# Hybrid decoder step: high and low weight parts interleaved word by word, products that run from the last column to the first

## The chip, the cores and the metric

The kernel runs on one core of one Trainium2 chip. The metric is the device time of one execution in microseconds. Three runs of the kernel before gave 1304.06, 1305.18 and 1305.57 us; the median is 1305.18 us.

## The reference

Two layers of a decoder step, over 256 prompt tokens and 8 sample tokens with the same weights (264 tokens in all, D = 1024, FFN width 2816), in float32. Cut to what matters:

```
h = x + 0.5 * swiglu_ffn(rms_norm(x), w_gate_up1, w_down1)
p = rms_norm(h) @ w_in                       # attention q,k,v | delta q,k,v | z | beta | alpha | two gates
A = sliding_window_attention(...) @ w_attn_o
B = gated_delta_net(...) @ w_dn_o
h = h + (sigmoid(gate_a) * A + sigmoid(gate_d) * B) @ w_out
y = h + 0.5 * swiglu_ffn(rms_norm(h), w_gate_up2, w_down2)
```

Nearly all of the arithmetic is in the products with the weight matrices.

## The kernel before

All activations stand transposed: features on the 128 partitions, the 264 tokens along the free dimension, so one tile is 128 x 264. The weights are the stationary operand. The host lays them out as a stream of units; a unit is 16 tiles of 128 x 128 float32 words (1 MB), and a layer has 96 units: 22 for gate and up of the first FFN, 12 for its down projection, 1 for beta and alpha, 19 for `w_in`, 4 for the branch projections, 4 for `w_out`, 22 and 12 for the second FFN.

TensorE multiplies float32r words, which keep fewer bits than float32. So each weight and each activation is split in two parts: high (the value cast to float32r) and low (what is left over, again float32r). A product of a weight tile with an activation tile is three matmuls into the same PSUM region: high x high, high x low, low x high. That is `product`, L331 to L336. Each matmul loads its weights anew (LDWEIGHTS, PEld in the profile) while the matmul before it runs.

A unit passes through a ring of three slots:

- SyncE's queue brings it from HBM into a slot of `raw` (L2404, L2406), once both split passes of the unit that stood there are done.
- ScalarE (ACT) casts it to the high part, `split_head` (L306 to L310): `whi<-raw`. It waits until TensorE is done with the slot.
- VectorE (DVE) subtracts for the low part, `split_tail` (L312 to L316): `wlo<-raw,whi`. In the FFN stages it does a unit in one pass of 2048 columns (1536 for the last third of a down pair), in the mixing stage in two halves of 1024 (`split_half`).
- TensorE waits for the low part (`wait_unit`) and runs the unit's products, which signal that the slot is free.

ACT and DVE do this beside their other work: the gate nonlinearities (L456 to L519), residuals and norms (L387 to L406), and in the mixing stage (`pe_mix`, `act_mix`, `dve_mix`) the convolution, attention and delta rule, whose small steps are written by hand into the slots between the tiles of `w_in`. The order of the instructions on each engine is that of the program; semaphores tie the engines together. At the start, the first two units are split in halves, so that TensorE can begin early (L2444 to L2457, L2507 to L2521).

The helper `slot` (L259) picks tiles `lo` to `hi` of slot `r` in any of the three buffers. `raw`, `whi` and `wlo` each have 3 x 16 x 128 words a partition (L233 to L235), and in each the 128 words of a tile are adjacent. The moving operands are tiles of `xh`/`xl` (scaled input of the FFNs and of `w_in`), `hh`/`hl` (the gated hidden tiles), `oah`/`oal`, `odh`/`odl` (branch outputs) and `mixh`/`mixl`; each tile has 264 adjacent words. An output is the first 264 words of a PSUM bank of 512.

Besides the products TensorE runs small matmuls and transposes of the mixing stage, which don't use `product`: the triangular solve (L1018, L1087, L1106), predictions from the state (L1663) and others.

Of the kernel before, what the change touches and what calls it, by code (L numbers as in the profile page):

```python
# [7 lines left out]
F32 = mybir.dt.float32  # L8
F32R = mybir.dt.float32r
ACT = mybir.ActivationFunctionType  # L10
ALU = mybir.AluOpType
AX = mybir.AxisListType

P = 128
# [8 lines left out]
KT = D_MODEL // P  # L23
FT = D_FF // P
UT = 16
RING = 3
AHEAD = 2
W_IN_TILES = 38
# [11 lines left out]
UNITS = U_D2 + 12  # L40
assert UNITS == 96 and UNITS % RING == 0
STREAM = DEPTH * UNITS + AHEAD
D_LAST = 2 * FT - 2 * UT


def used_tiles(u):
# [4 lines left out]
    for d in (U_D1, U_D2):  # L51
        if d <= u < d + 12 and (u - d) % 3 == 2:
            return D_LAST
    return UT

# [162 lines left out]
def build(nc, stream, xT, params, consts, outs, ins, plan):  # L218

    ctx = ExitStack()  # L220
    with ctx:
# [4 lines left out]
        def place(name, cols, dt=F32, at=None):  # L226
            off = top[0] if at is None else at
            t = nc.alloc_sbuf_tensor_at(name, [P, cols], dt, offset=base0 + 4 * off)
            if at is None:
                top[0] += -(-cols // 8) * 8  # L230
            return t

        raw = place("raw", RING * UT * P)  # L233
        whi = place("whi", RING * UT * P, F32R)
        wlo = place("wlo", RING * UT * P, F32R)  # L235
        x = place("x", KT * N)
        xh, xl = place("xh", KT * N, F32R), place("xl", KT * N, F32R)
        con = place("con", NCON)
# [19 lines left out]

        def slot(t, r, lo=0, hi=UT):  # L259
            return t[:, (r * UT + lo) * P:(r * UT + hi) * P]  # L260


        def sig(name, per_layer, before=0):
# [3 lines left out]
        w_head = sig("w_head", UNITS)  # L267
# [7 lines left out]
        first_head = ctx.enter_context(nc.semaphore("first_head"))  # L275
        second_head = ctx.enter_context(nc.semaphore("second_head"))
# [28 lines left out]
        def split_head(L, u, r, use):  # L305

            nc.scalar.wait_ge(w_loaded[r], L * (16 * UNITS // RING) + (use * 16 + 16))
            nc.scalar.wait_ge(w_used.sem, w_used.at(L, u - 2))
            n = used_tiles(u) if isinstance(u, int) else UT
            nc.scalar.copy(slot(whi, r, 0, n), slot(raw, r, 0, n)).then_inc(w_head.sem, 1)  # L310

        def split_tail(L, u, r, lo, hi):  # L312

            nc.vector.wait_ge(w_head.sem, w_head.at(L, u + 1))
            return nc.vector.tensor_tensor(slot(wlo, r, lo, hi), slot(raw, r, lo, hi),  # L315
                                           slot(whi, r, lo, hi).bitcast(F32), ALU.subtract)  # L316

        def split_whole(L, u, r):

# [8 lines left out]
            else:  # L328
                split_tail(L, u, u % RING, 0, mid)

        def product(out, r, t, mh, ml, start, stop, m=P):  # L331

            wh, wl = slot(whi, r, t, t + 1)[:, 0:m], slot(wlo, r, t, t + 1)[:, 0:m]
            nc.tensor.matmul(out, wh, mh, start=start, stop=False)  # L334
            nc.tensor.matmul(out, wh, ml, start=False, stop=False)  # L335
            return nc.tensor.matmul(out, wl, mh, start=False, stop=stop)  # L336
# [2101 lines left out]
        @block.scalar  # L2438
        def _(act):
            act.dma_start(par_all[:, :], params).then_inc(par_in, 16)  # L2440
            for n in (1, 3):
                act.dma_start(x[:, 2 * n * N:2 * (n + 1) * N], xT[:, 2 * n * N:2 * (n + 1) * N]).then_inc(x_in[n], 16)
            act.wait_ge(first_loaded, 16)
            nc.scalar.copy(slot(whi, 0, 0, KT), slot(raw, 0, 0, KT)).then_inc(first_head, 1)  # L2444
            act.wait_ge(par_in, 16)
            for m in range(KT):
                if m % 2 == 0:
                    act.wait_ge(x_in[m // 2], 16)
                nc.scalar.activation(tile_of(xh, m), tile_of(x, m), ACT.Copy,
                                     scale=par_all[:, C_N1 + m:C_N1 + m + 1]).then_inc(xh_done.sem, 1)  # L2450
            act.wait_ge(w_loaded[0], 16)
            nc.scalar.copy(slot(whi, 0, KT, UT), slot(raw, 0, KT, UT)).then_inc(w_head.sem, 1)
            act.wait_ge(w_loaded[1], 16)
            nc.scalar.copy(slot(whi, 1, 0, KT), slot(raw, 1, 0, KT)).then_inc(second_head, 1)
            nc.scalar.copy(slot(whi, 1, KT, UT), slot(raw, 1, KT, UT)).then_inc(w_head.sem, 1)
            act.wait_ge(w_loaded[2], 16)
            nc.scalar.copy(slot(whi, 2), slot(raw, 2)).then_inc(w_head.sem, 1)  # L2457
            for m in range(KT):
                if m == 2:
                    split_head(0, RING, 0, 1)  # L2460
                if m >= 2:
                    act.wait_ge(acc_done.sem, m - 1)
                nc.scalar.activation(tile_of(sq, m % 2), tile_of(x, m), ACT.Square).then_inc(sq_done.sem, 1)
            split_head(0, RING + 1, 1, 1)
            for L in range(DEPTH):
                for s in (a_ba, a_conv, a_dn, a_at, a_sd, a_gate, a_ad):
                    s.layer()
                act.wait_ge(par_ready.sem, par_ready.at(L, 1))
                act_gate_up(L, 0)
                if L == 0:  # L2470
                    act.dma_start(con[:, K_LE:NCON], consts[:, K_LE:NCON]).then_inc(consts_in, 16)
                act_loads(L)
                act_down(L, 0)
                act_mix(L)
                act_out_done(L)
                act_gate_up(L, 1)
                act_down(L, 1)
# [13 lines left out]
        @block.vector  # L2491
        def _(dve):
            nc.vector.memset(acc[:, :], 0.0).then_inc(acc_clear.sem, 1)
            nc.vector.memset(small[:, :], 0.0).then_inc(ready0, 1)
            nc.vector.memset(bt[:, :], 0.0).then_inc(ready0, 1)
            nc.vector.memset(avar[:, :], 1.0).then_inc(ready0, 1)
            nc.vector.memset(prod[:, :], 0.0).then_inc(ready0, 1)
            nc.vector.memset(qsq[:, :], 0.0).then_inc(ready0, 1)
            nc.vector.sem_inc(win_free.sem, 2)
            nc.vector.memset(var[:, :], 1.0).then_inc(ready0, 1)  # L2500
            nc.vector.memset(rst[:, :], 1.0).then_inc(ready0, 1)
            nc.vector.memset(rs[:, :], 1.0).then_inc(ready0, 1)
            nc.vector.sem_inc(glu_free.sem, RING)
            nc.vector.sem_inc(h_ready.sem, RING)
            nc.vector.sem_inc(x_done.sem, KT)
            dve.wait_ge(first_head, 1)
            nc.vector.tensor_tensor(slot(wlo, 0, 0, KT), slot(raw, 0, 0, KT), slot(whi, 0, 0, KT).bitcast(F32),  # L2507
                                    ALU.subtract).then_inc(first_tail, 1)
            dve.wait_ge(par_in, 16)
            for m in range(KT):  # L2510
                if m % 2 == 0:
                    dve.wait_ge(x_in[m // 2], 16)
                dve.wait_ge(xh_done.sem, m + 1)
                nc.vector.scalar_tensor_tensor(out=tile_of(xl, m), in0=tile_of(x, m), scalar=par_all[:, C_N1 + m:C_N1 + m + 1],  # L2514
                                               in1=tile_of(xh, m).bitcast(F32), op0=ALU.mult,
                                               op1=ALU.subtract).then_inc(xl_done.sem, 1)
            split_tail(0, 0, 0, KT, UT).then_inc(w_tail.sem, 1)
            dve.wait_ge(second_head, 1)
            nc.vector.tensor_tensor(slot(wlo, 1, 0, KT), slot(raw, 1, 0, KT), slot(whi, 1, 0, KT).bitcast(F32),
                                    ALU.subtract).then_inc(second_tail, 1)  # L2520
            split_tail(0, 1, 1, KT, UT).then_inc(w_tail.sem, 1)  # L2521
            split_whole(0, 2, 2)
            dve.wait_ge(acc_clear.sem, 1)
            for m in range(KT):
                if m:
                    dve.wait_ge(acc_done.sem, m)
                dve.wait_ge(sq_done.sem, m + 1)
                nc.vector.tensor_tensor(acc[:, :], acc[:, :], tile_of(sq, m % 2), ALU.add).then_inc(acc_done.sem, 1)
            dve.wait_ge(ones_in, 16)
            for L in range(DEPTH):  # L2530
                for s in (v_ba, v_conv, v_dn, v_at, v_sd, v_gate, v_ad):
                    s.layer()
                dve.wait_ge(xh_done.sem, xh_done.at(L, 0))
                dve.wait_ge(xl_done.sem, xl_done.at(L, 0))
                nc.vector.tensor_copy(par[:, :], par_all[:, L * NPAR:(L + 1) * NPAR]).then_inc(par_ready.sem, 1)
                dve.wait_ge(par_ready.sem, par_ready.at(L, 1))
                dve_gate_up(L, 0)
                dve_down(L, 0)
                dve_mix(L)
                dve_gate_up(L, 1)  # L2540
                dve_down(L, 1)
# [48 lines left out]
```

## Time and profile before

| | |
|---|---|
| median of three runs | 1305.18 us |
| profiled execution, its span from the first to the last instruction | 1302.0 us |
| TensorE matmuls (PE), busy | 1282.0 us, 98% |
| weight loads (PEld), busy | 1261.0 us, 97% |
| VectorE (DVE), busy | 914.5 us, 70% |
| ScalarE (ACT), busy | 597.7 us, 46% |
| GpSimd (POOL), busy | 42.8 us, 3% |
| DMA engines, stream of weights | 44.7% of 16 engines |

The times shown beside the trace are those of the runs; of the profiled execution the span is the only time that stands in the record. Busy time counts a stretch once, however many instructions overlap in it. Matmuls overlap: each is recorded for 284 ns on average, while the next one starts before it ends. So the pace of TensorE is read from the starts of its matmuls in the timeline, or from their number in a stretch, and not from their durations. A group in the views has the line, the engine, the operation, output <- inputs, the shape, and the number of instructions.

### The profile page before, as it was taken

To read this page: it belongs to the slowest core of one execution; us is meant where nothing else is said; L and a number is where in the kernel's file an instruction comes from. 1 tells how busy PE (TensorE), PEld (TensorE's weight loads), DVE (VectorE), ACT (ScalarE), POOL (GpSimd) and SP (SyncE) were. 2 spreads that over 40 slices of the span, in tenths; PEclk is the share of its full clock that TensorE was granted. 3 is DMA by queue.
4 is the path that set the end of the run, shared out by engine and by line. 5 is a ranking of instruction groups with operands and counts; after the bars stand their busy time and mean duration, and the time that the engine had idled before them with its cause. 6 is when DMAs were issued, how large, how long until landed. Compare 5 with 4: busy or idle time off the path is not lost.

```text
span 1302.0 us, 26228 instructions
## 1 busy us (share of the span) xinstructions
PE 1282.0 (98%) x10520; PEld 1261.0 (97%) x10520; DVE 914.5 (70%) x1621; ACT 597.7 (46%) x835; POOL 42.8 (3%) x57
## 2 busy tenths in 40 slices
PE   7999999999999999999999999999999999999999
PEld 6999999999998999999999999999999989999999
DVE  6777656876668977775567775578666688777756
ACT  5444443543445544443444444455334555444443
POOL 0000001101000000000000000001010000000000
PEclk9999999999999999999999999999999999999999
DMA  7455756423333645545545556544223435555554
GB/s 264 157 183 179 264 193 248 172 72 104 123 113 113 212 163 194 185 171 199 203 154 189 189 182 241 194 163 152 76 80 122 138 130 197 190 177 180 191 197 162
DMA packets 34052, 221.87 MB, mean 170 GB/s; under 512 B 4416, under 2 KB 5760, under 8 KB 8608
## 3 DMA queue, kind: packets, MB, share of 16 engines
q1 hardware_dynamic: 29088, 205.19, 44.7%
q10 hardware_dynamic: 4672, 13.45, 2.9%
q0 software_dynamic: 224, 2.28, 0.4%
q8 instruction: 48, 0.79, 0.2%
q14 instruction: 20, 0.16, 0.0%
HBM read 214.69 MB, written 8.49 MB: 171 GB/s over the span
## 4 chain that ended last, share of the span: by engine, by line
PE 90%; DVE 6%; ACT 2%; issue 1%; DMA 1%; POOL 0%; DVEq 0%; SPq 0%; ACTq 0%; POOLq 0%
PE bank L334 27%; PE bank L335 26%; PE bank L336 26%; DVE wlo L315 2%; PE bank L1087 1%; PE bank L1018 1%; PE bank L1106 1%; PE bank L1663 1%; DVE cv L855 1%; PE bank L930 1%; ACT whi L310 1%; PE bank L673 0%; DMA x<-xT 0%; PE bank L1573 0%; DMA raw<-stream 0%
## 5 line engine op out<-in xcount | busy, mean ns | idle before, releaser
L334 PE MATMUL bank<-xh,whi 128*128 128x264 f32 x2032 | 594.7, 293 | 10.9 <-DVE xl L2514 8.9
L335 PE MATMUL bank<-xl,whi 128*128 128x264 f32 x2032 | 577.0, 284 | 0.0
L336 PE MATMUL bank<-xh,wlo 128*128 128x264 f32 x2032 | 576.6, 284 | 0.0
L315 DVE TENSOR_TENSOR wlo<-raw,whi 128x2048 fp32r<-128x2048 f32 (+2 forms) x248 | 437.3, 1769 | 32.8 <-ACT whi L310 31.5
L334 PEld LDWEIGHTS bank<-xh,whi 128*128 128x128 f32 x2032 | 384.1, 189 | 16.5 <-DVE wlo L2507 8.9
L335 PEld LDWEIGHTS bank<-xl,whi 128*128 128x128 f32 x2032 | 384.5, 189 | 0.1
L336 PEld LDWEIGHTS bank<-xh,wlo 128*128 128x128 f32 x2032 | 382.2, 188 | 0.0
L310 ACT CAST whi<-raw 128x2048 fp32r<-128x2048 f32 (+1 forms) x191 | 354.9, 1859 | 30.7 <-PE bank L336 25.8
L334 PE MATMUL bank<-hh,whi 128*128 128x264 f32 x704 | 200.3, 285 | 0.0
L336 PE MATMUL bank<-hh,wlo 128*128 128x264 f32 x704 | 199.9, 284 | 0.0
L335 PE MATMUL bank<-hl,whi 128*128 128x264 f32 x704 | 198.7, 282 | 0.0
L335 PEld LDWEIGHTS bank<-hl,whi 128*128 128x128 f32 x704 | 132.6, 188 | 0.0
L334 PEld LDWEIGHTS bank<-hh,whi 128*128 128x128 f32 x704 | 132.5, 188 | 0.0
L336 PEld LDWEIGHTS bank<-hh,wlo 128*128 128x128 f32 x704 | 132.4, 188 | 0.0
L519 ACT CAST hh<-tbuf 128x264 f32 (+1 forms) x88 | 36.4, 414 | 203.1 <-DVE tbuf L462 203.1
L403 ACT ACTIVATE xh<-x,par 128x264 fp32r<-128x264 f32 x48 | 24.8, 517 | 154.9 <-DVE x L387 154.9
L460 DVE TENSOR_TENSOR gbuf<-tbuf,bank 128x264 f32<-128x264 f32 x88 | 37.8, 429 | 73.4 <-PE bank L336 70.9
L456 DVE SCALAR_TENSOR_TENSOR tbuf<-tbuf,gbuf 128x264 f32<-128x264 f32 x88 | 38.2, 434 | 47.5 <-ACT tbuf L517 47.5
L387 DVE SCALAR_TENSOR_TENSOR x<-bank,x 128x264 f32<-128x264 f32 x48 | 20.6, 430 | 67.5 <-PE bank L336 67.2
L517 ACT ACTIVATE tbuf<-gbuf 128x264 f32<-128x264 f32 x88 | 37.3, 424 | 64.9 <-DVE gbuf L485 64.9
L392 DVE SCALAR_TENSOR_TENSOR xl<-x,par,xh 128x264 fp32r<-128x264 f32 x48 | 23.7, 493 | 28.1 <-ACT xh L403 28.1
L462 DVE TENSOR_TENSOR tbuf<-gbuf,rs 128x264 f32<-128x264 f32 x88 | 38.3, 435 | 3.0
(398 smaller groups left out, 1382.6 us busy)
## 6 DMA issues: line engine op xcount, KB each, us to landing
raw<-stream SPq DMA_DIRECT2D x193, 1024.0 KB, 4.9
states<-states ACTq DMA_DIRECT2D x4, 1024.0 KB, 5.1
out_dns<-states ACTq DMA_DIRECT2D x8, 512.0 KB, 3.6
con<-consts ACTq DMA_DIRECT2D x1, 1057.0 KB, 4.9
raw<-stream SPq DMA_DIRECT2D x2, 512.0 KB, 6.6
kc<-kct ACTq DMA_DIRECT2D x2, 512.0 KB, 6.6
vc<-vct ACTq DMA_DIRECT2D x2, 512.0 KB, 8.5
out_ks<-kcache POOLq DMA_DIRECT2D x2, 508.0 KB, 4.0
```

What stands on the lines that cost most here:

```text
L310: nc.scalar.copy(slot(whi, r, 0, n), slot(raw, r, 0, n)).then_inc(w_head.sem, 1)
L315: return nc.vector.tensor_tensor(slot(wlo, r, lo, hi), slot(raw, r, lo, hi), slot(whi, r, lo, hi).bitcast(F32), ALU.subtract)
L334: nc.tensor.matmul(out, wh, mh, start=start, stop=False)
L335: nc.tensor.matmul(out, wh, ml, start=False, stop=False)
L336: return nc.tensor.matmul(out, wl, mh, start=False, stop=stop)
L392: nc.vector.scalar_tensor_tensor(out=tile_of(xl, m), in0=tile_of(x, m), scalar=par[:, col + m:col + m + 1], in1=tile_of(xh, m).bitcast(F32 ...
L403: nc.scalar.activation(tile_of(xh, m), tile_of(x, m), ACT.Copy, scale=par[:, col + m:col + m + 1]).then_inc(xh_done.sem, 1)
L456: nc.vector.scalar_tensor_tensor(out=t, in0=t, scalar=1.0, in1=g, op0=ALU.add, op1=ALU.mult).then_inc(glu_a.sem, 1)
L460: nc.vector.tensor_tensor(g, t, banks[2 * j + 1][:, 0:N], ALU.mult).then_inc(glu_free.sem, 1)
L462: nc.vector.tensor_tensor(t, g, rs[:, :], ALU.mult).then_inc(glu_h.sem, 1)
L517: nc.scalar.activation(tile_of(tbuf, j), tile_of(gbuf, j), ACT.Tanh, scale=0.5).then_inc(glu_t.sem, 1)
L519: nc.scalar.copy(hh_tile(f), tile_of(tbuf, j)).then_inc(glu_hh.sem, 1)
```

## The change

The two buffers of split weights become one, `whl`, of twice the size. A float32r word of the high part and the word of the low part of the same weight stand next to each other, the high one first. The new helper `part(v, r, lo, hi)` gives the high (`HI`) or low (`LO`) words of tiles `lo` to `hi` in slot `r`: every second word. ScalarE's casts write them with that step, VectorE's subtractions read the high and write the low words so, and TensorE's weight loads read them so. In `product` the output region and both moving operands are given in reverse, `[:, ::-1]`: the last of the 264 columns is read and written first. The parameter `m` of `product`, which no caller passed, is gone. Nothing else differs: the same instructions in the same order with the same semaphores, on the same values.

```diff
-        whi = place("whi", RING * UT * P, F32R)
-        wlo = place("wlo", RING * UT * P, F32R)
+        whl = place("whl", RING * UT * P * 2, F32R)
...
+        def part(v, r, lo=0, hi=UT):
+            return whl[:, 2 * (r * UT + lo) * P:2 * (r * UT + hi) * P].rearrange("p (n two) -> p n two", two=2)[:, :, v]
...
-            nc.scalar.copy(slot(whi, r, 0, n), slot(raw, r, 0, n)).then_inc(w_head.sem, 1)
+            nc.scalar.copy(part(HI, r, 0, n), slot(raw, r, 0, n)).then_inc(w_head.sem, 1)
...
-            return nc.vector.tensor_tensor(slot(wlo, r, lo, hi), slot(raw, r, lo, hi),
-                                           slot(whi, r, lo, hi).bitcast(F32), ALU.subtract)
+            return nc.vector.tensor_tensor(part(LO, r, lo, hi), slot(raw, r, lo, hi),
+                                           part(HI, r, lo, hi).bitcast(F32), ALU.subtract)
...
-        def product(out, r, t, mh, ml, start, stop, m=P):
-
-            wh, wl = slot(whi, r, t, t + 1)[:, 0:m], slot(wlo, r, t, t + 1)[:, 0:m]
+        def product(out, r, t, mh, ml, start, stop):
+
+            wh, wl = part(HI, r, t, t + 1), part(LO, r, t, t + 1)
+            out, mh, ml = out[:, ::-1], mh[:, ::-1], ml[:, ::-1]
             nc.tensor.matmul(out, wh, mh, start=start, stop=False)
             nc.tensor.matmul(out, wh, ml, start=False, stop=False)
             return nc.tensor.matmul(out, wl, mh, start=False, stop=stop)
```

The split passes at the start (L2444, L2452 to L2457 on ScalarE, L2507 and L2519 on VectorE) are changed in the same way.

## Rows read from the trace of the kernel before

**Rows 1.** The page, part 1: busy us, share of the span, instructions.

```profile
PE 1282.0 (98%) x10520; PEld 1261.0 (97%) x10520; DVE 914.5 (70%) x1621; ACT 597.7 (46%) x835; POOL 42.8 (3%) x57
```

**Rows 2.** The page, part 4: the chain that ended last, by engine and by line.

```profile
PE 90%; DVE 6%; ACT 2%; issue 1%; DMA 1%; POOL 0%; DVEq 0%; SPq 0%; ACTq 0%; POOLq 0%
PE bank L334 27%; PE bank L335 26%; PE bank L336 26%; DVE wlo L315 2%; PE bank L1087 1%; PE bank L1018 1%; PE bank L1106 1%; PE bank L1663 1%; DVE cv L855 1%; PE bank L930 1%; ACT whi L310 1%; PE bank L673 0%; DMA x<-xT 0%; PE bank L1573 0%; DMA raw<-stream 0%
```

**Rows 3.** Waits of PE, longest in total first: us in total, times, longest.

```profile
PE bank L334 <- DVE xl L2514: 8.9, 1, 8.9
PE bank L1138 <- ACT m0P L1153: 2.2, 2, 1.1
```

**Rows 4.** Groups of instructions by line and shape: busy us, mean ns, idle before.

```profile
L334 PE MATMUL bank<-xh,whi 128*128 128x264 f32 x2032 | 594.7, 293 | 10.9 <-DVE xl L2514 8.9 <-DVE wlo L315 1.7
...
L336 PEld LDWEIGHTS bank<-xh,wlo 128*128 128x128 f32 x2032 | 382.2, 188 | 0.0
L310 ACT CAST whi<-raw 128x2048 fp32r<-128x2048 f32 x173 | 329.3, 1905 | 27.5 <-PE bank L336 25.8 <-DVE par L2535 0.7 <-DMA raw<-stream 0.3
L315 DVE TENSOR_TENSOR wlo<-raw,whi 128x2048 fp32r<-128x2048 f32 x120 | 274.3, 2286 | 28.0 <-ACT whi L310 27.0 <-ACT whi L2457 1.0
L334 PE MATMUL bank<-hh,whi 128*128 128x264 f32 x704 | 200.3, 285 | 0.0
...
L315 DVE TENSOR_TENSOR wlo<-raw,whi 128x1024 fp32r<-128x1024 f32 x112 | 136.0, 1216 | 2.6 <-ACT whi L310 2.2 <-ACT whi L2452 0.3
...
L336 PE MATMUL bank<-mixh,wlo 128*128 128x264 f32 x128 | 36.3, 283 | 0.0
...
L315 DVE TENSOR_TENSOR wlo<-raw,whi 128x1536 fp32r<-128x1536 f32 x16 | 28.1, 1759 | 2.2 <-ACT whi L310 2.2
...
L310 ACT CAST whi<-raw 128x1536 fp32r<-128x1536 f32 x16 | 23.5, 1468 | 3.2 <-issue 3.2
...
L334 PE MATMUL bank<-oah,whi 128*128 128x264 f32 x64 | 18.7, 292 | 0.6 <-DVE gt L752 0.6
...
L334 PE MATMUL bank<-odh,whi 128*128 128x264 f32 x64 | 18.3, 287 | 1.3 <-DVE odl L1288 1.3
...
L1087 PE MATMUL bank<-m0T,m0B 128*128 128x64 f32 x96 | 12.0, 268 | 0.0
```

**Rows 5.** Timeline of PE, 100 to 103 us: start us, duration us, instruction.

```profile
99.73 0.29 PE L334 MATMUL bank<-xh,whi 128*128 128x264 f32 x1
...
102.88 0.28 PE L336 MATMUL bank<-xh,wlo 128*128 128x264 f32 x1
```

**Rows 6.** Timeline of PE in the first microseconds.

```profile
9.47 0.42 PE L336 MATMUL bank<-xh,wlo 128*128 128x264 f32 x1
...
12.77 0.42 PE L336 MATMUL bank<-xh,wlo 128*128 128x264 f32 x1
```

**Rows 7.** Timeline of PE around eight matmuls of 64 columns.

```profile
262.83 1.00 PE L1087 MATMUL bank<-m0T,m0B 128*128 128x64 f32 x8
```

**Rows 8.** Busy us by stretch: PE, PEld, DVE, ACT, POOL, granted clock, DMA.

```profile
100.00:200.00 100.00, 100.00 (x829) 100.00 (x828) 62.43 (x79) 41.98 (x46) 1.85 (x5) 1.00 0.59 211
226.00:440.00 214.00, 211.02 (x1727) 201.80 (x1726) 157.99 (x374) 100.86 (x192) 14.47 (x15) 1.00 0.36 123
600.00:650.00 50.00, 50.00 (x415) 50.00 (x414) 26.55 (x28) 20.77 (x23) 0.00 (x0) 1.00 0.55 197
```

**Rows 9.** Timeline of DVE, 386 to 387.5 us.

```profile
386.36 0.16 DVE L1675 TENSOR_TENSOR dlt<-bank,abc 128x16 f32<-128x16 f32 x1
...
386.77 0.17 DVE L1683 TENSOR_TENSOR dlt<-dlt,abc 128x16 f32<-128x16 f32 x1
...
387.19 0.17 DVE L1687 TENSOR_TENSOR tmp<-tmp,osq 128x16 f32<-128x16 f32 x1
```

**Rows 10.** Line L1118: ns shortest, median, longest, then first and last start.

```profile
L1118 DVE TENSOR_TENSOR m1T<-m1T,bank x10: 406/420/423, 301.3 to 981.5; 128x256 f32<-128x256 f32 x10
```

**Rows 11.** Line L315 alone in the mixing stage: us, DVE busy (instructions).

```profile
226.00:440.00 214.00, 51.00 (x42) 1.00 0.36 123
```

More of the change, by code:

```diff
@@ L25 @@
 UT = 16
+HI, LO = 0, 1
 RING = 3
@@ L2443, in _ @@
             act.wait_ge(first_loaded, 16)
-            nc.scalar.copy(slot(whi, 0, 0, KT), slot(raw, 0, 0, KT)).then_inc(first_head, 1)
+            nc.scalar.copy(part(HI, 0, 0, KT), slot(raw, 0, 0, KT)).then_inc(first_head, 1)
             act.wait_ge(par_in, 16)
@@ L2451, in _ @@
             act.wait_ge(w_loaded[0], 16)
-            nc.scalar.copy(slot(whi, 0, KT, UT), slot(raw, 0, KT, UT)).then_inc(w_head.sem, 1)
+            nc.scalar.copy(part(HI, 0, KT, UT), slot(raw, 0, KT, UT)).then_inc(w_head.sem, 1)
             act.wait_ge(w_loaded[1], 16)
-            nc.scalar.copy(slot(whi, 1, 0, KT), slot(raw, 1, 0, KT)).then_inc(second_head, 1)
-            nc.scalar.copy(slot(whi, 1, KT, UT), slot(raw, 1, KT, UT)).then_inc(w_head.sem, 1)
+            nc.scalar.copy(part(HI, 1, 0, KT), slot(raw, 1, 0, KT)).then_inc(second_head, 1)
+            nc.scalar.copy(part(HI, 1, KT, UT), slot(raw, 1, KT, UT)).then_inc(w_head.sem, 1)
             act.wait_ge(w_loaded[2], 16)
-            nc.scalar.copy(slot(whi, 2), slot(raw, 2)).then_inc(w_head.sem, 1)
+            nc.scalar.copy(part(HI, 2), slot(raw, 2)).then_inc(w_head.sem, 1)
             for m in range(KT):
@@ L2506, in _ @@
             dve.wait_ge(first_head, 1)
-            nc.vector.tensor_tensor(slot(wlo, 0, 0, KT), slot(raw, 0, 0, KT), slot(whi, 0, 0, KT).bitcast(F32),
+            nc.vector.tensor_tensor(part(LO, 0, 0, KT), slot(raw, 0, 0, KT), part(HI, 0, 0, KT).bitcast(F32),
                                     ALU.subtract).then_inc(first_tail, 1)
@@ L2518, in _ @@
             dve.wait_ge(second_head, 1)
-            nc.vector.tensor_tensor(slot(wlo, 1, 0, KT), slot(raw, 1, 0, KT), slot(whi, 1, 0, KT).bitcast(F32),
+            nc.vector.tensor_tensor(part(LO, 1, 0, KT), slot(raw, 1, 0, KT), part(HI, 1, 0, KT).bitcast(F32),
                                     ALU.subtract).then_inc(second_tail, 1)
```

## The prediction, made before the changed kernel ran

> **What bounds the kernel now.** I read the page's busy times first. PE stands at 1282.0 of 1302.0 us, DVE at 914.5, ACT at 597.7 [rows 1]; in the chain that ended last PE has 90%, the DVE pass that makes the low part of the weights 2% and the ACT pass that makes the high part 1% [rows 2]. So TensorE is the bound, and the next question is what sets its pace. The waits of PE answer whether anything starves it: after the start, which costs 8.9 us, the longest are 2.2 us and less [rows 3]. The groups of instructions then say what PE does. The three lines of `product` run 2032 times on `xh`/`xl`, 704 on `hh`/`hl`, 128 on `mixh`, 64 each on `oah` and `odh`: 2992 products of three matmuls, 8976 of PE's 10520 matmuls [rows 1, 4]. Each takes its own weight load, 188 ns, beside the matmul before it [rows 4].
>
> The timeline gives the pace. From 99.73 to 102.88 us 26 steps of one matmul pass, 3.15 us / 26 = 121.2 ns [rows 5]; the stretch from 100 to 200 us holds 829 matmuls, 100 / 829 = 120.6 ns, at a granted clock of 1.00 [rows 8]. I take 120.9. 8976 x 0.1209 = 1085 us of the 1302. The rest are 1544 other matmuls, which the change leaves alone, and the few waits.
>
> Is 120.9 ns the time of the 264 columns, or of something else? The first microseconds help. From 9.47 to 12.77 us the same matmuls start every 3.30 / 15 = 220.0 ns [rows 6], which is 264 columns at 1.2 per ns, TensorE's lower level of 1.2 GHz, and nothing over (the column of the granted clock reads 1.00 there too, so I go by the spacing). At 2.4 GHz the columns alone are 110.0 ns. So 10.9 ns of each step are not columns: they appear only at the upper level, where the weight load (0.19 us) stands closer to its successor. Where the moving operand is short, the weight loads come closer: eight matmuls of 64 columns on `m0T,m0B` stand in 1.00 us and last 268 ns each on average, so they start (1000 - 268) / 7 = 105 ns apart [rows 4, 7]. So a load needs at most 105 ns, and has some 16 ns of room in a step of 121.
>
> **The change part by part.** Same instructions on every engine, same counts, same semaphores, same bytes by DMA; the ring of three slots and every due time stay. The buffer is as large as the two that it replaces, so nothing else moves. Only addresses change, in four streams:
>
> (a) ACT writes the high part to every second word: 173 passes of 2048 columns in 329.3 us, 16 of 1536 in 23.5 and a few short ones [rows 4]. A column costs (1905 - 1468) / 512 = 0.854 ns [rows 4]. Nothing like this write is in the trace. Lower bound 0. Upper bound: each word costs twice, +1.75 us on a pass of 2048. ACT is busy 41.98 us of 100 in the densest stage [rows 8], that is 2.43 us of a unit of 48 matmuls (48 x 0.1209 = 5.80 us), and 4.18 would still fit. I take 0.
>
> (b) DVE reads the high part from every second word and writes the low part so: L315 does 120 passes of 2048, 112 of 1024 and 16 of 1536 columns, 385,024 in all, and two passes of 1024 at the start stand in other lines, 387,072 together [rows 4]. A column costs (2286 - 1216) / 1024 = 1.045 ns. The nearest rows are small: L1675 reads every second word of a bank, 16 columns, in 0.16 us, where L1683 and L1687 with adjacent words take 0.17 [rows 9]. At twice the cost per column it would be 17 ns above the others; it is below. It reads PSUM and writes adjacent words, so it only leans one way. L1118, whose first level walks runs of two words with gaps of two, takes 406 to 423 ns over all its levels [rows 10]: gaps between pairs cost nothing. I take 0, by these rows. Upper bound: twice per column, 387,072 x 1.045 = +404 us of DVE.
>
> The Trainium skill (Vector Engine (DVE) Microarchitecture Reference, section 5.2, Measured stream behaviour on trn2) says that a port streams at full rate only over runs of at least two adjacent words, and gives about 1.7 to 2.5 ns per column for words that stand apart by kilobytes or by 24 words. It does not have a step of two. Its rule speaks against this change: by an estimate from its figures over this kernel's 1.045 ns the passes would cost 1.6 to 2.4 times as much. It is the rival "DVE" below. This trace agrees with it as far as pairs go (406 to 423 ns), and no row shows a single word with a gap in a long pass.
>
> (c) The weight load reads every second word. Lower bound below zero, since the 10.9 ns over the columns may come from load and matmul meeting in memory. Upper bound: the load takes twice its 105 ns, and a step goes to 210 ns, +89 ns. I take 0: the load moves 128 words in a step in which the moving operand moves 264 from the same memory, so a word of the load has twice the time of a word there.
>
> (d) The moving operand is read, and the bank written, backwards. The words are the same and adjacent; only the order turns. No row has a backward stream. Lower bound: minus 10.9 ns a step. Upper bound: one column per 0.833 ns, the 220 ns of rows 6, +99 ns. I take 0, because pairs of adjacent words stay pairs in either direction (264 is even, and each tile and bank starts at its first column).
>
> The Trainium skill (PSUM, Specifications) says that lines are 8 bytes and that an access pattern which is not contiguous slows matmuls significantly. If a backward write counts as such, the sum would be that of the rival "PE slower"; if pairs are what counts, zero. No run or row here shows it yet.
>
> Sum: 0 + 0 + 0 + 0 on a profiled span of 1302.0 us; the median of the runs is 1305.18, 3.2 above, which I add back. Forecast 1305.2 us. What the zeroes hide behind: (a) and (b) behind PE's pace with 3.4 and 2.2 us free in a unit of 5.80 (DVE: 62.43 of 100 us, 3.62 a unit [rows 8]); (c) behind the moving operand with 16 ns; (d) behind nothing: each ns there is 9.0 us.
>
> **The rivals.**
> *PE faster.* The 10.9 ns over the columns is a cost that does not shrink with the clock, as a collision of two reads in one memory would not. The change turns the order of one read and the spacing of the other, so the meeting may end. For it: 220.0 ns has no such excess, at the level where the memory has twice the time. Against: the step keeps at 121 whichever tiles are read, 120.6 ns with `xh` and 50 / 415 = 120.5 ns with `hh` (600 to 650 us) [rows 8], as a fixed cost of the swap of weights would. All of it is 8976 x 10.9 = 98 us, 1207 us; the half is 1256, which I take as its time.
>
> *DVE.* Each separate word costs twice. In a gate-up unit DVE goes from 3.62 to 3.62 + 2.14 = 5.76 us of 5.80: just hidden. In the mixing stage (226 to 440 us) it has 157.99 of 214 us, and the 42 passes of 1024 columns that stand there [rows 8, 11] add 45: 203, 95%. Over the kernel 914.5 + 404 = 1319 us, more than the span. Filled to 95% that is 1388, with the 3.2 about 1391. If a word costs half as much more, DVE is at 1117 and hidden but for its 2% of the chain [rows 2] (26 us, half more: +13) and a little queueing: 1320. For it: DVE is the second engine by far. Against: rows 9. Decides from about 1.5 times per column on. Its marker would be L315 at 3.3 to 4.4 us instead of 2.29.
>
> *PE slower*, the case on the other side. One stream (load with gaps, or a backward one) is served at half rate: the step goes to the 220 ns of the start, 8976 x 0.0991 = +890, 2195 us; a loss of only 5 ns would be +45, 1350. For it: (d) has no cover, and no row shows a backward stream. Against: the loads have room, and line by line the same words are read. It decides from the first ns, since PE is the bound.
>
> *The change does nothing that it says*: excluded, the addresses are in the operands.
>
> **How the numbers follow.** A measurement of this kernel tells about 0.2% (2.6 us) from no change; the three runs lie within 1.5 us. No change: 0.40, between 1302.6 and 1307.8. PE faster: 0.30, 1207 to 1300. DVE: 0.16, 1310 to 1391 and, at more than twice, beyond. PE slower: 0.14, half of it small (to 1400), half near 2195. The predicted time is that of the likeliest case, 1305. The likeliest case's own range is 1302 to 1308. For 8 in 10 the range must take in both signs: from 1222, which leaves 0.04 of PE faster below, to 1390, which leaves 0.06 of DVE and 0.07 of PE slower above. Faster 0.30, same 0.40, slower 0.30.
>
> **What would show it.** In the timeline of the changed kernel the step of `product` should stay at 121 ns, the load at 188 ns, L315 at 2286 ns and L310 at 1905 ns for 2048 columns. A step below 119 ns is the first rival, above 123 the third; the load's own duration tells whether (c) or (d) made it. L315 above 3 us with PE waiting for `whl` is the second. The prediction is wrong if the step moves by more than 0.3 ns, since 8976 of them make 2.7 us.

## The result: slower by 4.25 us

| | before | after |
|---|---|---|
| median of seven runs each | 1304.34 us (1303.74 to 1305.57) | 1308.59 us (1307.01 to 1309.98) |
| span of the profiled execution | 1302.0 us | 1305.2 us (its run: 1307.01) |

The ratio is 1.0032, with a 95% interval from 1.0022 to 1.0041: slower, by more than the 0.2% that tell a difference, where no change was forecast. The profile shows 3.2 us of it, in a run in which the mean granted clock was 1.000. Of the changed kernel's other six runs, five took 1308.4 to 1308.8 us at a mean clock of 0.999, and one took 1309.98 us at 0.997; experiments 3 and 4 show what such a clock costs. The seven runs before are mixed too: four took 1303.7 to 1304.4 us and three 1305.2 to 1305.6. In the later rounds the kernel before stood at 1304.9 to 1305.4 us whenever its mean clock was under 1.000, and near 1303.8 otherwise. Against 1303.8, the profiled run of the changed kernel is 3.2 us slower and its median 4.8.

The page after, part 1 (busy us, share, instructions) and part 4 (the chain that ended last):

```profile
PE 1282.8 (98%) x10520; PEld 1262.2 (97%) x10520; DVE 914.5 (70%) x1621; ACT 650.3 (50%) x835; POOL 43.1 (3%) x57
...
PE 88%; DVE 7%; ACT 3%; issue 1%; DMA 1%; POOL 0%; DVEq 0%; SPq 0%; ACTq 0%; POOLq 0%
PE bank L338 26%; PE bank L340 25%; PE bank L339 25%; DVE whl L318 2%; PE bank L1091 1%; PE bank L1022 1%; ACT whl L313 1%; PE bank L1110 1%; DVE cv L859 1%; PE bank L1667 1%; PE bank L934 1%; DMA x<-xT 0%; PE bank L677 0%; PE bank L1577 0%; DMA raw<-stream 0%
```

Against [rows 1] one engine has changed: ACT, 597.7 to 650.3 us. DVE is the same to a tenth. Against [rows 2] PE lost two points of the chain, and DVE and ACT gained one each. Groups by line and shape (busy us, mean ns, idle before), L310 being L313 now and L315 L318:

```profile
L338 PEld LDWEIGHTS bank<-xh,whl 128*128 128x128 f32 x2032 | 396.4, 195 | 16.8 <-DVE whl L2511 8.8 <-issue 4.2 <-DVE whl L318 2.4
...
L313 ACT CAST whl<-raw 128x2048 fp32r<-128x2048 f32 x173 | 378.3, 2188 | 22.8 <-PE bank L340 21.6 <-DVE par L2539 0.7
...
L318 DVE TENSOR_TENSOR whl<-raw,whl 128x2048 fp32r<-128x2048 f32 x120 | 274.7, 2289 | 32.6 <-ACT whl L313 31.5 <-ACT whl L2461 1.1
```

Against [rows 4]: a cast takes 2188 ns for 1905, a weight load 195 for 188, a DVE pass 2289 for 2286. DVE's idle time behind the cast rose from 27.0 to 31.5 us. By stretch (busy us and instructions of PE, PEld, DVE, ACT, POOL, granted clock, DMA):

```profile
100.00:200.00 100.00, 100.00 (x828) 100.00 (x827) 63.07 (x78) 47.94 (x46) 2.14 (x5) 1.00 0.59 207
226.00:440.00 214.00, 210.54 (x1721) 201.42 (x1720) 157.28 (x372) 104.72 (x191) 14.48 (x15) 1.00 0.36 125
600.00:650.00 50.00, 50.00 (x414) 50.00 (x413) 26.13 (x27) 22.61 (x21) 0.00 (x0) 1.00 0.55 196
```

Against [rows 8] PE runs 828 matmuls for 829 and 414 for 415 where it never waits: its pace is as before. In the mixing stage it runs 1721 for 1727. The longest waits of PE behind the start (us in total, times, longest):

```profile
PE bank L1142 <- ACT m0P L1157: 2.2, 2, 1.1
PE bank L338 <- DVE whl L318: 2.2, 1, 2.2
PE bank L353 <- DVE acc L2532: 1.5, 1, 1.5
```

The wait for the low part was 1.69 us before. The same matmul now starts 0.82 us later (timeline of PE, before and changed: start, duration, and in brackets the idle time and its releaser):

```profile
56.50 0.39 PE L334 MATMUL bank<-xh,whi 128*128 128x264 f32 x1 [1.69 <-DVE wlo L315]
...
57.32 0.40 PE L338 MATMUL bank<-xh,whl 128*128 128x264 f32 x1 [2.16 <-DVE whl L318]
```

The wait for `acc` (0.7 us before) grew for another reason. Under the first matmuls PE's step changed from 220 to 121 ns at 12.5 us, where it did so at 13.65 us before, so PE came to that wait half a microsecond earlier; it left it 0.34 us later (23.94 against 23.60). Two kernels that take no more time, the reversal alone and the tile-by-tile buffer below, wait 1.3 and 1.2 us there.

To find where the 3.2 us arise I set the starts of equal instructions of the two profiles against each other. On ACT and DVE the changed kernel is late by 0.33 us at 17 us, 0.59 at 43.5, 0.83 at 52.4; then nothing is added until 150 us. It loses 0.02 us in each output tile of the first down projection (0.2 to 208 us) and half a microsecond between 226 and 238 us, where the mixing stage begins. The second layer repeats the last two, but not the steps at 43 and 52 us: 3.1 to 3.2 at the end.

On PE itself, which sets the time, the lateness at 23 us is 0.34. That may be chance: kernels with a cast of 1.9 us lie between -0.28 and +0.30 there, those with a longer one between -0.02 and +0.34. Behind it PE's lateness jumps at five places alone, by 0.47 us at 54.5 us, 0.23 and 0.25 at 233.7 and 237.8, and 0.22 and 0.24 at 876.1 and 880.2 in the second layer: 1.4 us in all. The other 1.3 us come in small steps in the down projections and the mixing stages. Two of the five places show how. ACT, before, then changed:

```profile
41.68 1.91 ACT L310 CAST whi<-raw 128x2048 fp32r<-128x2048 f32 x1
43.49 0.42 ACT L517 ACTIVATE tbuf<-gbuf 128x264 f32<-128x264 f32 x1
...
229.45 1.90 ACT L310 CAST whi<-raw 128x2048 fp32r<-128x2048 f32 x1
...
42.03 2.16 ACT L313 CAST whl<-raw 128x2048 fp32r<-128x2048 f32 x1
44.08 0.42 ACT L521 ACTIVATE tbuf<-gbuf 128x264 f32<-128x264 f32 x1
...
230.44 2.12 ACT L313 CAST whl<-raw 128x2048 fp32r<-128x2048 f32 x1
```

DVE, before and changed:

```profile
231.38 1.23 DVE L315 TENSOR_TENSOR wlo<-raw,whi 128x1024 fp32r<-128x1024 f32 x1 [0.71 <-ACT whi L310]
...
232.60 1.23 DVE L318 TENSOR_TENSOR whl<-raw,whl 128x1024 fp32r<-128x1024 f32 x1 [0.93 <-ACT whl L313]
```

ACT works in order. At 42 us the activation that feeds the gate stands behind the cast; before, the two started 1.81 us apart, now 2.05. The same happens at 50.5 us, and what DVE makes from both activations is late when PE waits for the low part before 57 us: the jump of 0.47. At 230 us DVE waits for the cast itself, 0.93 us for 0.71, and what follows on DVE is late with it: PE's matmuls on `con,m0B` start at 235.23 instead of 234.02, 1.21 us late, where the cast had started 0.99 late. Hidden in the mean, the cast is on PE's path at five places in the two layers.

### The profile page after: what moved, and what is told of

Same layout as the page of the kernel before. It is cut to its first block, busy times and chain, and to the rows that moved or that the text cites. A ratio compares the mean times of both kernels' runs of the same rounds, so it can differ in the third digit from the quotient of the medians.

```text
span 1305.2 us, 26228 instructions
## 1 busy us (share of the span) xinstructions
PE 1282.8 (98%) x10520; PEld 1262.2 (97%) x10520; DVE 914.5 (70%) x1621; ACT 650.3 (50%) x835; POOL 43.1 (3%) x57
## 4 chain that ended last, share of the span: by engine, by line
PE 88%; DVE 7%; ACT 3%; issue 1%; DMA 1%; POOL 0%; DVEq 0%; SPq 0%; ACTq 0%; POOLq 0%
PE bank L338 26%; PE bank L340 25%; PE bank L339 25%; DVE whl L318 2%; PE bank L1091 1%; PE bank L1022 1%; ACT whl L313 1%; PE bank L1110 1%; DVE cv L859 1%; PE bank L1667 1%; PE bank L934 1%; DMA x<-xT 0%; PE bank L677 0%; PE bank L1577 0%; DMA raw<-stream 0%
## 5 line engine op out<-in xcount | busy, mean ns | idle before, releaser
L338 PE MATMUL bank<-xh,whl 128*128 128x264 f32 x2032 | 597.2, 294 | 11.4 <-DVE xl L2518 8.9
L339 PE MATMUL bank<-xl,whl 128*128 128x264 f32 x2032 | 577.9, 284 | 0.0
L340 PE MATMUL bank<-xh,whl 128*128 128x264 f32 x2032 | 577.2, 284 | 0.0
L318 DVE TENSOR_TENSOR whl<-raw,whl 128x2048 fp32r<-128x2048 f32 (+2 forms) x248 | 438.0, 1771 | 38.8 <-ACT whl L313 37.3
L313 ACT CAST whl<-raw 128x2048 fp32r<-128x2048 f32 (+1 forms) x191 | 407.8, 2136 | 25.9 <-PE bank L340 21.6
L338 PEld LDWEIGHTS bank<-xh,whl 128*128 128x128 f32 x2032 | 396.4, 195 | 16.8 <-DVE whl L2511 8.8
L339 PEld LDWEIGHTS bank<-xl,whl 128*128 128x128 f32 x2032 | 397.5, 196 | 0.1
L340 PEld LDWEIGHTS bank<-xh,whl 128*128 128x128 f32 x2032 | 396.2, 195 | 0.0
L340 PE MATMUL bank<-hh,whl 128*128 128x264 f32 x704 | 201.3, 286 | 0.0
L339 PE MATMUL bank<-hl,whl 128*128 128x264 f32 x704 | 200.5, 285 | 0.0
L338 PE MATMUL bank<-hh,whl 128*128 128x264 f32 x704 | 200.2, 284 | 0.0
L340 PEld LDWEIGHTS bank<-hh,whl 128*128 128x128 f32 x704 | 137.4, 195 | 0.0
L339 PEld LDWEIGHTS bank<-hl,whl 128*128 128x128 f32 x704 | 137.0, 195 | 0.0
L338 PEld LDWEIGHTS bank<-hh,whl 128*128 128x128 f32 x704 | 136.9, 195 | 0.0
```

The lines of the kernel that those rows point to most:

```text
L313: nc.scalar.copy(part(HI, r, 0, n), slot(raw, r, 0, n)).then_inc(w_head.sem, 1)
L318: return nc.vector.tensor_tensor(part(LO, r, lo, hi), slot(raw, r, lo, hi), part(HI, r, lo, hi).bitcast(F32), ALU.subtract)
```

## The experiments

The kernel before, timed beside them, gave medians of 1303.7 to 1303.8 us. The question was which of the casts, the gapped weight loads and the backward streams costs the time, and what each does to the others.

**1. One part of the change at a time.** First the change without its reversal:

```diff
             wh, wl = part(HI, r, t, t + 1), part(LO, r, t, t + 1)
-            out, mh, ml = out[:, ::-1], mh[:, ::-1], ml[:, ::-1]
```

> The changed kernel without the reversal: products read and write forward. Theory A (the ScalarE cast to every second word costs 0.28 us more per 2048 columns, and the kernel pays where that cast is waited for): all of the loss stays, ratio 1.002 to 1.004, cast 2188 ns, load 195 ns. Rival B (the backward streams carry the loss): ratio 1.000, though the cast may still take 2188 ns.

Measured: 1319.70 us, 1.0123 [1.0108, 1.0139]. Half of the change costs nearly four times the whole. Groups and the steady stretch of this kernel:

```profile
L337 PEld LDWEIGHTS bank<-xh,whl 128*128 128x128 f32 x2032 | 398.4, 196 | 15.4 <-DVE whl L2510 8.6 <-issue 4.0 <-DVE whl L318 1.9
...
L313 ACT CAST whl<-raw 128x2048 fp32r<-128x2048 f32 x173 | 366.6, 2121 | 25.8 <-PE bank L339 24.3 <-DVE par L2538 0.7 <-DMA raw<-stream 0.2
```

```profile
100.00:200.00 100.00, 100.00 (x817) 100.00 (x816) 63.31 (x78) 46.78 (x46) 2.09 (x5) 1.00 0.56 203
```

817 matmuls in 100 us are 122.4 ns each: 1.5 to 1.8 ns more than with 828 or 829, and 1.6 times 8976 is 14 us. Then the reversal alone, in the kernel before:

```diff
+            out, mh, ml = out[:, ::-1], mh[:, ::-1], ml[:, ::-1]
```

> The kernel before with the reversal alone: output and moving operands from the last column to the first, the two weight buffers as before. Theory A: ratio 1.000 (within 0.0005), cast 1905 ns, load 188 ns, step 120.9 ns. Rival B: 1.002 to 1.004, with the drift of about 0.02 us per output tile of the down stages.

Measured: 1304.05 us, 1.0003 [0.9994, 1.0012]; 827 matmuls in 100 us. Backward streams alone can't be told from nothing, but for 0.02 us per output tile in the down projections.

**2. Is it the load?** The kernel before with `whi` and `wlo` apart, each load taking every second word of two neighbouring tiles:

```diff
-            wh, wl = slot(whi, r, t, t + 1)[:, 0:m], slot(wlo, r, t, t + 1)[:, 0:m]
+            wh, wl = [slot(v, r, t // 2 * 2, t // 2 * 2 + 2).rearrange("p (n two) -> p n two", two=2)[:, :, t % 2]
+                      for v in (whi, wlo)]
```

> The kernel before, but the weight loads take every second word over two neighbouring tiles (first the even, then the odd words), so the products multiply with mixed-up weights. Casts, subtractions and moving operands are unchanged. It isolates the load. Theory A says 1.000 to 1.0005: loads take 195 instead of 188 ns, hidden in the step of 120.9 ns, shown only where a load follows a wait or an engine's other matmuls (some 0.6 us in the down stages). Rival C (the longer load is what costs): 1.002 or more.

Measured: 1318.04 us, 1.0112 [1.0097, 1.0128], with casts at 1907 ns:

```profile
L335 PEld LDWEIGHTS bank<-xh,whi 128*128 128x128 f32 x2032 | 398.4, 196 | 15.2 <-DVE wlo L2508 8.7 <-issue 4.0 <-DVE wlo L315 1.5
```

```profile
100.00:200.00 100.00, 100.00 (x817) 100.00 (x816) 62.53 (x78) 42.34 (x46) 1.85 (x5) 1.00 0.57 204
```

So the load's gaps alone make the step of 122.4 ns. In the change something takes this away again. The two backward streams were given to the kernel of this diff one by one, the moving operand first:

```diff
+            mh, ml = mh[:, ::-1], ml[:, ::-1]
```

> The kernel before with the load that takes every second word (weights mixed up, as in the run of the gaps alone, 1.0112) and with the moving operands alone read backwards; the output is written forward, so columns land mirrored. Theory D (two reads of SBUF meet, the load and the moving operand; their relative direction decides): the step falls back to 120.9 ns and the ratio to 1.000 to 1.001. Rival E (the direction of the write to PSUM is what helps): 1.011 as with the gaps alone.

Then the output instead:

```diff
+            out = out[:, ::-1]
```

> The same with the output alone written backwards and the moving operands read forward (columns mirrored, weights mixed up). Theory D: 1.011, step 122.4 ns. Rival E: 1.000 to 1.001.

Measured: 1304.81 us, 1.0007 [0.9998, 1.0016] with the moving operand backward, and 1319.02 us, 1.0110 [1.0095, 1.0126] with the output. The stretch of the first, then its loads:

```profile
100.00:200.00 100.00, 100.00 (x828) 100.00 (x827) 62.32 (x79) 41.71 (x46) 1.85 (x5) 1.00 0.59 211
```

```profile
L336 PEld LDWEIGHTS bank<-xh,whi 128*128 128x128 f32 x2032 | 396.6, 195 | 16.0 <-DVE wlo L2509 8.7 <-issue 4.2 <-DVE wlo L315 1.9
```

The load itself is hardly shorter, 195 for 196 ns, and yet the step is whole again. It is the direction of the moving read that matters. The direction of the PSUM write gives nothing back: with the output backward the stretch from 100 to 200 us holds 813 matmuls for 817, and the span is 1317.4 us against 1316.2.

How much is left with the moving operand backward? The medians are too close to tell (the interval begins at 0.9998). By the starts on PE from 23 us to the end, this kernel is 1.1 us late, and the kernel with both streams backward and adjacent loads 0.3. The steady step, from the starts between 100 and 200 us, is the same in both, 121.2 ns for 121.0 before; the difference arises in the two mixing stages, where gapped loads stand beside the small matmuls.

**3. Is it the cast's length?** The kernel before, addresses untouched, each cast cut into four adjacent quarters, which lengthens it by three starts (ACT is busy 376.5 us with the 173 casts, 2176 ns each, for 1905):

```diff
-            nc.scalar.copy(slot(whi, r, 0, n), slot(raw, r, 0, n)).then_inc(w_head.sem, 1)
+            for q in range(4):
+                cast = nc.scalar.copy(slot(whi, r, n // 4 * q, n // 4 * (q + 1)), slot(raw, r, n // 4 * q, n // 4 * (q + 1)))
+            cast.then_inc(w_head.sem, 1)
```

> The kernel before, but each ScalarE cast of a unit is done in four instructions of a quarter each, to adjacent words. Two casts of 1024 columns start 0.96 us apart where the columns alone take 0.87, so an instruction adds some 0.09 us: three more make about 0.27 us per unit, the same length that the gaps added, with no gap anywhere. Theory A: ratio 1.002 to 1.003, with the same jumps at 43 to 52 us and 228 to 237 us. Rivals B and C: 1.000.

Measured: 1308.14 us, 1.0032 [1.0020, 1.0044], the same ratio as the change, without a gapped word. Its stretches:

```profile
22.00:30.00 8.00, 6.42 (x39) 6.26 (x40) 4.99 (x12) 2.92 (x6) 0.85 (x1) 0.79 0.25 91
...
58.00:62.00 4.00, 3.61 (x21) 3.61 (x22) 3.37 (x7) 2.10 (x6) 0.00 (x0) 0.70 0.63 205
```

PE waits 2.2 us for the low part here, as in the changed kernel, and before that 1.6 us for `acc`. Behind both waits the granted clock falls, to a mean of 0.79 and 0.70 in these stretches, where the kernel before keeps 1.00: 21 matmuls in 4 us instead of 35. The same five places as in the changed kernel cost 1.6 us together by the starts, and each of the two falls costs 1.6 more. So a longer cast costs twice, by its waits and by the clock after the waits.

**4. The cast's gaps alone.** `whl` as in the change, but TensorE loads adjacent words and nothing runs backward:

```diff
-            wh, wl = part(HI, r, t, t + 1), part(LO, r, t, t + 1)
+            wh, wl = [whl[:, (2 * (r * UT + t) + v) * P:(2 * (r * UT + t) + v + 1) * P] for v in (HI, LO)]
```

> Casts and subtractions write every second word as in the changed kernel, but the weight loads take 128 adjacent words (high and low words mixed up) and the products run forward. It isolates the passes of ScalarE and VectorE. Theory A: all of the changed kernel's loss, 1.002 to 1.0035, with PE's step at 120.9 ns. Theory H says the same, and that the cast is only slowed by TensorE's loads: with adjacent loads it would be nearer to 1.98 us (7% over 1905, as before TensorE starts, where 1024 columns took 1.11 instead of 1.04 us) and the ratio below 1.002.

Measured: 1306.64 us, 1.0021 [1.0012, 1.0030].

```profile
L313 ACT CAST whl<-raw 128x2048 fp32r<-128x2048 f32 x173 | 364.4, 2107 | 24.4 <-PE bank L339 22.9 <-DVE par L2538 0.7 <-DMA raw<-stream 0.2
...
L318 DVE TENSOR_TENSOR whl<-raw,whl 128x2048 fp32r<-128x2048 f32 x120 | 274.4, 2287 | 30.9 <-ACT whl L313 29.8 <-ACT whl L2460 1.1
```

```profile
57.00:60.00 3.00, 3.00 (x14) 3.00 (x15) 2.37 (x6) 1.06 (x4) 0.00 (x0) 0.50 0.65 175
60.00:63.00 3.00, 3.00 (x25) 3.00 (x25) 2.51 (x4) 2.45 (x2) 0.00 (x0) 0.95 0.60 197
```

The cast alone has 202 of its 283 ns. And here the clock is seen at work: after a wait of 2.0 us (PE is busy 1.01 us of the 3 from 54 to 57) PE runs 14 matmuls in 3 us at a granted 0.50, its level of 1.2 GHz, then 25. By the starts PE is 0.47 us late behind the wait and 2.00 us late at 62 us, so the fall costs 1.5 us. The runs say the same: the two of eleven whose mean clock was 1.000 took 1305.0 and 1305.2 us, the seven at 0.999 1306.3 to 1306.9, the two at 0.997 1307.9 and 1308.0. The five places cost 1.0 us here, with a cast that is 0.20 us longer, for 1.4 us with 0.28.

**5. What in the writes slows the cast?** The change with split passes that write runs of two words, then of four, high and low in turn, in the same buffer; `runs` stands in for `part` in all of them, and the loads stay at every second word:

```diff
+        def runs(v, r, lo=0, hi=UT):
+            return whl[:, 2 * (r * UT + lo) * P:2 * (r * UT + hi) * P].rearrange("p (n two e) -> p n two e", two=2, e=2)[:, :, v]
...
-            nc.scalar.copy(part(HI, r, 0, n), slot(raw, r, 0, n)).then_inc(w_head.sem, 1)
+            nc.scalar.copy(runs(HI, r, 0, n), slot(raw, r, 0, n)).then_inc(w_head.sem, 1)
```

> The changed kernel, but ScalarE and VectorE write (and VectorE reads) the high and low words in runs of two with gaps of two; the loads still take every second word, so the products mix high and low words. Theory A (the gap between single words makes the cast 2188 ns, and that is what the changed kernel pays): the cast goes back to about 1905 ns, the ratio to 1.000 to 1.001. Rival F (the cast is longer because its words share lines with what VectorE writes and TensorE reads): the cast stays near 2188 ns and the ratio near 1.003.

Measured: 1308.59 us, 1.0035 [1.0023, 1.0047]; the cast takes 2189 ns. So it isn't the single words: pairs slow the cast as much. With `e=4`:

> The changed kernel with the split passes writing runs of four words with gaps of four (loads still every second word, streams backward; weights mixed up). Theory G (a write costs per 16 bytes touched, half filled by single words and by pairs): the cast returns to about 1905 ns and the ratio to about 1.0005. Rival F (its words stand among words that others read and write): 2188 ns and 1.003.

```profile
L316 ACT CAST whl<-raw 128x2048 fp32r<-128x2048 f32 x173 | 328.9, 1902 | 27.9 <-PE bank L343 26.2 <-DVE par L2542 0.7 <-DMA raw<-stream 0.5
```

Measured: 1304.68 us, 1.0007 [0.9998, 1.0016]. With runs of four words, 16 bytes, the cast is whole again, and the ratio falls from 1.0032 to 1.0007: three quarters of the loss were the cast's, its waits and the falls of the clock behind them (one run of ten had one). The five jumps are gone from PE's starts. What is left is that of the gapped loads with a backward operand in experiment 2, 1.0007 and 1.1 us by the starts too.

**6. Interleaving as such.** High and low part in turn tile by tile (`e=P`), loads adjacent, nothing backward:

> The changed buffer with the parts alternating tile by tile (128 high words, then 128 low words), loads of adjacent words, streams forward; nothing is left out. Theory G and F both: cast 1905 to 1915 ns, load 188 ns, step 120.9 ns, ratio 1.000. If the cast stays long, the interleaving as such (twice the span) is the cause and not the word order.

Measured: 1303.80 us, 1.0000 [0.9990, 1.0009]; cast 1904 ns, load 188 to 189. One buffer for both parts costs nothing; it is the fine order of the words that does.

**7. Out of the path.** In the gate-up units where ACT's cast stood ahead of the activation, it is put behind it:

```diff
+                late = u is not None and (cold or f > 0)
...
-                    if u > RING + 1 or u and not cold:
+                    if (u > RING + 1 or u and not cold) and not late:
...
+                if late and (u > RING + 1 or u and not cold):
+                    split_head(L, u0 + u, (u0 + u) % RING, (u0 + u) // RING)
```

> The kernel before, but in the first units of each gate-up stage ScalarE does the tanh of a unit before the cast of the unit two or more ahead, not after it. If the casts before those tanhs stand on the chain (DVE waits 1.36 us for the tanh at 43.9 and 52.8 us), the kernel becomes faster by up to 2 us a time where TensorE then waits less: 0.996 to 0.999. Rival: the later cast delays VectorE's subtraction and TensorE's next unit instead, 1.000 or more.

Measured in the kernel before: 1303.35 us, 0.9993 [0.9984, 1.0002]: 0.45 us less by the medians, not told from no change. By the starts it gains 0.36 us at 54.5 us, where PE waits 1.3 us for 1.7, and no run of eleven has a clock under 1.000. The same edit in the changed kernel:

> The changed kernel with the order on ScalarE that gave 0.9993 on the kernel before: in the first units of each gate-up stage the tanh goes ahead of the cast. Theory A: the part of the loss at 43 and 53 us (0.5 us, and what follows from it) goes, the rest at the start, at 23 and at 230 us stays: 1.001 to 1.0025. Rival: no better than the changed kernel, 1.003.

Measured: 1308.26 us, 1.0031 [1.0020, 1.0043], no better than the change. From 23 to 56 us DVE's starts gain 0.1 us on the changed kernel's and no more, since at 54.57 us DVE now waits 0.63 us for the cast itself. A wait of 2.1 us for the low part is left on PE, and behind it the clock falls:

```profile
22.00:30.00 8.00, 6.65 (x54) 6.29 (x53) 5.65 (x15) 3.24 (x4) 0.85 (x1) 1.00 0.37 122
52.00:58.00 6.00, 3.92 (x29) 3.72 (x28) 4.29 (x7) 3.20 (x5) 0.00 (x0) 0.92 0.10 40
58.00:62.00 4.00, 4.00 (x26) 4.00 (x26) 3.22 (x4) 4.00 (x4) 0.00 (x0) 0.70 0.68 262
```

**The kernels together.** Runs with a mean granted clock under 1.000 are those in which it fell for some microseconds:

| kernel | cast, ns | load, ns | matmuls in 100 us | clock under 1.000 in | ratio |
|---|---|---|---|---|---|
| before | 1905 | 188 | 829 | 12 of 67 runs | 1 |
| changed | 2188 | 195 | 828 | 6 of 7 | 1.0032 |
| written in pairs | 2189 | 195 | 828 | 4 of 6 | 1.0035 |
| changed, activation first | 2185 | 196 | 828 | 6 of 7 | 1.0031 |
| cast in four parts | 4 x 616, overlapping: 2176 | 189 | 829 | 6 of 6 | 1.0032 |
| cast gaps only | 2107 | 189 | 828 | 9 of 11 | 1.0021 |
| written in fours | 1902 | 195 | 828 | 1 of 10 | 1.0007 |
| load gaps, operand backward | 1906 | 195 | 828 | 1 of 10 | 1.0007 |
| tile by tile | 1904 | 189 | 828 | 2 of 10 | 1.0000 |
| backward only | 1904 | 189 | 827 | 2 of 11 | 1.0003 |
| before, activation first | 1904 | 189 | 828 | 0 of 11 | 0.9993 |
| load gaps, forward | 1907 | 196 | 817 | 1 of 4 | 1.0112 |
| load gaps, output backward | 1907 | 196 | 813 | 0 of 4 | 1.0110 |
| change without reversal | 2121 | 196 | 817 | 1 of 4 | 1.0123 |

With PE at full pace, a long cast and a fallen clock go together, in five kernels of five. With a cast of 1.9 us it is less frequent: 12 of the 67 runs of the kernel before, 7 of them among the 22 of one round. In the last row PE is slower by 1.2%, and its wait before 57 us is 1.7 us.

## Why the prediction was wrong

**The step that failed is (a)**, ACT's casts at nothing. Two things were wrong in it. The first is the size. I had bounds of 0 and 1.75 us a pass, no row like the write, and took the end that was 0; it is 0.28 us (2188 - 1905), a sixth of the way. The second is the cover, which matters more. I compared 2.43 us of ACT with the 5.80 us of a unit, which is right in the steady stage: there 0.28 us more cost nothing (828 matmuls for 829). But a mean over a stage hides nothing at its edges. Nor was that stage the densest one for ACT, as I wrote: [rows 8] have 100.86 of 214 us in the mixing stage, 47%, and four of the five places where the cast costs time lie there. The rows for this were on my page: ACT's cast had 1% of the chain [rows 2], and DVE idled 27.0 us behind it [rows 4]. I had charged DVE's 2% in just this way in the rival. For ACT it would have been 1% of 1302, 13 us, times 283 / 1905: 1.9 us (1.0 to 2.9, since the 1% is rounded). The starts on PE give 1.4 us at the five places. The rest of the profile's 3.2 us is 1.3 of (c) and (d) and 0.3 at the start that can't be told from chance.

The runs add what none of my terms had: a fall of the granted clock behind a wait that is longer by the cast, 1.5 us each time, in six of seven runs.

**The base of the sum was off as well.** I added 3.2 us to the span of 1302.0 to come to the median of 1305.18. In every run on record the time lies 1.7 to 1.9 us above the span, so the profile belongs to a run of about 1303.8 us, and 1.4 of my 3.2 was what runs with a fallen clock take longer. The clock of those three runs isn't on record; their times fit it.

**(b) DVE at nothing: right.** 2289 for 2286 ns, with two gapped reads or writes of three. The rival "DVE" with its 1391 us fell. [Rows 9] and [rows 10] leaned the right way. The Trainium skill (Vector Engine (DVE) Microarchitecture Reference, section 5.2, Measured stream behaviour on trn2) asks for runs of two adjacent words; for a step of two words this kernel doesn't bear that out, and the measurement decides.

**(c) the load at nothing: wrong by itself.** The load did become longer, 188 to 195 ns, and the "16 ns of room" weren't room: alone it costs 1.6 ns a step and 14.2 us. That it fitted into the step was inferred from matmuls of 64 columns, which are another neighbour, and the 105 ns were misread: the first of the eight starts 59 ns before the second, the others 110 to 113 ns apart, as their loads do. The room by those rows was 9 ns.

**(d) the backward streams at nothing: right alone (1304.05 us), and by luck in the sum.** The reversal is what takes the cost of (c) away: (c) and (d) together are 1.0 us by the medians (1304.81 against 1303.80) and 1.1 by the starts, not 0 and 0. I had treated the two as separate terms, and only as a possible gain thought of the meeting of the two reads. The rule on PSUM (the Trainium skill, PSUM — Partial Sum Buffer, Specifications (TRN2): patterns that aren't contiguous slow matmuls) isn't borne out for a backward one: 1.0003 with it. Beside gapped loads the output backward gave 1.0110 against 1.0112, and a span longer by 1.2 us, about 0.1%.

**The rivals.** "PE faster" didn't happen: the 10.9 ns over the columns stayed in each of these kernels, and what makes them is open. "PE slower" happened in the change without its reversal, by 1.6 ns a step instead of the 5 I had priced. The chances were 0.30 for slower and 0.40 for no change; the time lies 3.6 us above the 1305.0 predicted, 0.6 outside the likeliest case's own range of 1302 to 1308, and inside the wide one. Of the signs that I had named, L310 above 1905 ns came true; the one that I had called decisive, a step moved by more than 0.3 ns, did not (121.0 to 121.2 ns between 100 and 200 us). The only sign with a wait in it was tied to a longer DVE pass.

**What stays open.** Why a moving operand read backward mends a gapped load: a load that walks its words in the other direction wasn't tried. Nor were loads in pairs of words. Why the cast takes 2107 ns beside adjacent loads, 2121 beside gapped ones with a forward operand, and 2188 beside gapped ones with a backward operand; that ACT's writes meet PE's reads in memory would fit, and is only argued: part of it is there before PE starts (the first cast of 1024 columns takes 1.11 for 1.04 us). For the changed kernel itself the fall of the clock is known from its runs' means, six of seven below 1.000, and from the profiles of three kernels with waits of 2.0 to 2.2 us; its own profile is of the run that kept 1.00, behind a wait of 2.16 us. Why one run falls and another with the same wait doesn't is open. So is the third of a microsecond at the start.

## What to carry to other kernels

"Hidden behind the bound engine" must be looked up where the instruction is waited for, not in its stage's mean: take its share of the chain and the idle time of those that wait for it, and charge the per cent of its growth on that. Two streams of one instruction pair, here the weight load and the moving read, aren't separate terms; test a pattern change in each with the other held. And if ScalarE writes interleaved data, try runs of four words or whole tiles: its cast was as short as an adjacent one in both here.

## What the chip showed unexpectedly

- ScalarE's cast into runs of one or two words with gaps as long takes 2189 or 2188 ns for 2048 columns, into runs of four 1902, into adjacent words 1905. VectorE's pass in the same patterns stays within 2286 to 2290. The Trainium skill (SBUF — State Buffer, Specifications (TRN2)) asks for two hits per line of 16 bytes. VectorE's passes agree with it; ScalarE's casts don't, at 2107 to 2189 ns with every second word or pair and 1902 with runs of four.
- A weight load of every second word costs TensorE 1.6 ns a step with a forward operand and nothing in the steady step with a backward one (121.2 ns with gapped and with adjacent loads), though the load takes 196 and 195 ns.
- With 0.3 to 0.5 us more of waiting before 57 us (2.0 to 2.2 us for 1.7), most runs show a clock that fell, in two profiles to 0.50 for 3 us right behind the wait. That costs 1.5 us, three times and more what the wait itself added.
- Cutting a cast of 2048 columns into four lengthened ACT's busy time from 41.98 to 48.45 us per 100 us, as much as the gapped words did (47.94).
